# Two subtractions of the expert stage: four column pieces each, or one instruction

**Profile.** How to read it: one execution, slowest core, us unless ns; L and a number is a source line. 1 busy time by engine, 2 the same in 40 slices (tenths; PEclk the granted TensorE clock), 3 DMA queues, 4 the chain that set the end, 5 groups by cost and what they waited for, 6 DMA issues and landing times. The chain is left out here.

```text
span 2872.3 us, 52231 instructions
## 1 busy us (share of the span) xinstructions
PE 2558.1 (89%) x20574; PEld 2157.0 (75%) x20574; DVE 1500.0 (52%) x3917; ACT 1035.0 (36%) x1819; POOL 796.4 (28%) x782
## 2 busy tenths in 40 slices
PE   7984887798866998799999987799999999999969
PEld 6983885686535977799999977677777777777748
DVE  3355444313744323468999945455555555555543
ACT  2112111213622120234444466544444444444431
POOL 0000000000000000001111355477767776776700
PEclk9986998897876999999999999899999999999989
DMA  3210000532202220145555534799999999999922
GB/s 119 82 35 21 4 4 18 172 98 65 70 28 67 74 88 30 59 153 179 183 185 184 166 139 175 279 373 365 352 353 350 361 361 347 357 355 361 340 100 70
DMA packets 206892, 511.27 MB, mean 178 GB/s; under 512 B 31938, under 2 KB 99010, under 8 KB 205186
## 3 DMA queue, kind: packets, MB, share of 16 engines
q1 hardware_dynamic: 150338, 340.04, 35.0%
q0 software_dynamic: 56320, 167.98, 15.5%
HBM read 463.49 MB, written 48.56 MB: 178 GB/s over the span
## 5 line engine op out<-in xcount | busy, mean ns | idle before, releaser
L2336 POOL TENSOR_TENSOR wide<-wide,sif 128x2048 f32<-128x2048 f32 (+1 forms) x10 | 52.7, 5267 | 1578.5 <-DVE wide L2452 1578.5
L2586 POOL DMA_INDIRECT dots<-dots,place x320 | 317.1, 991 | 189.5 <-issue 84.8
L2590 POOL DMA_INDIRECT v_row<-in_peer_v,expert x320 | 321.1, 1003 | 97.5 <-issue 97.5
L2201 PE MATMUL ps<-h_hi,u_hi 128*128 128x320 f32 x1024 | 321.3, 314 | 10.6 <-DVE u_lo L2358 10.6
L2201 PE MATMUL ps<-h_hi,u_lo 128*128 128x320 f32 x1024 | 317.5, 310 | 0.0
L2201 PE MATMUL ps<-h_lo,u_hi 128*128 128x320 f32 x1024 | 317.4, 310 | 0.0
L2612 PE MATMUL ps<-h_hi,u_hi 128*128 128x256 f32 x1024 | 298.7, 292 | 11.6 <-DVE u_lo L2718 11.6
L2612 PE MATMUL ps<-h_lo,u_hi 128*128 128x256 f32 x1024 | 290.6, 284 | 0.0
L2612 PE MATMUL ps<-h_hi,u_lo 128*128 128x256 f32 x1024 | 290.3, 283 | 0.0
L2726 DVE TENSOR_TENSOR v_lo<-v_raw,v_hi 128x256 fp32r<-128x256 f32 x512 | 183.2, 420 | 172.9 <-ACT v_hi L2670 170.8
L2612 PEld LDWEIGHTS ps<-h_hi,u_hi 128*128 128x128 f32 x1024 | 196.0, 191 | 85.9 <-issue 69.1
(11 more groups left out here) (489 smaller groups left out, 5248.3 us busy)
## 6 DMA issues: line engine op xcount, KB each, us to landing
u_raw<-in_peer_u SPq DMA_DIRECT2D x256, 512.0 KB
v_raw<-in_peer_v SPq DMA_DIRECT2D x128, 512.0 KB
dots<-dots SPq DMA_DIRECT2D x128, 160.0 KB, 1.8
g<-gate_matrix SPq DMA_DIRECT2D x32, 512.0 KB, 8.9
wt<-in_w_in SPq DMA_DIRECT2D x24, 512.0 KB, 3.6
pages<-in_cmp_pages SPq DMA_DIRECT2D x64, 128.0 KB, 2.0
kv_pages<-in_sel_pages SPq DMA_DIRECT2D x64, 128.0 KB, 2.0
wt<-in_w_zg SPq DMA_DIRECT2D x16, 512.0 KB, 3.6
```

Source lines behind the costliest of these rows:

```text
L2201: mm = nc.tensor.matmul(k.bank(j % 2, TX), lhs, r[:, c, TD:T], start=c == 0 and p == 0, stop=c == KD - 1 and p == 2)
L2336: nc.gpsimd.tensor_tensor(hot4, hot4, which, ALU.mult).then_inc(numbered, 1)
L2586: nc.gpsimd.indirect_dma_start(dots[:, s:s + 1], None, dots_flat, bass.IndirectOffsetOnAxis(f.place[:, s:s + 1], 0)).then_inc(d_got[s % SL ...
L2590: nc.gpsimd.indirect_dma_start(v_row(s), None, v_rows, bass.IndirectOffsetOnAxis(f.expert[:, s:s + 1], 0)).then_inc(v_got[s % SLOTS], 16)
```

**Old kernel.**

- median of 3 runs (lowest to highest): 2874.12 us (2872.01 to 2880.55)
- the profiled execution's own time, its span: 2874.12 us, 2872.3 us
- mean granted TensorE clock: 0.936
- window 2300 to 2500 us: TensorE busy: 200.00 us, granted clock 1.00
- the same window: VectorE, ScalarE, GpSimd busy: 103.40, 98.18, 139.63 us
- the same window: DMA share, rate: 0.97, 353 GB/s
- idle of GpSimd before an indirect DMA, released by TensorE's mix: 76.1 us in 41 times

**Task.**

```python
def peer_ffn(h, lp):
    ...
        cv, ci = lax.top_k(cand, PEER_TOPK)
        ...
        e = i1 * N_KEYS + i2
        gate = jax.nn.softmax(cv, -1)
        act = jax.nn.gelu(jnp.einsum('td,thkd->thk', hb, lp['peer_u'][e]).astype(jnp.float32))
        return jnp.einsum('thk,thkd->td', (gate * act).astype(hb.dtype), lp['peer_v'][e])
```

**Change tried.** The constant `PIECES` and the loops over it go. `u_lo` and `v_lo` are each made by one instruction over 128 x 1024 elements in place of four over 128 x 256. What is computed, the waits and the signals are the same; the signal came from the last piece and comes from the one instruction now.

```diff
--- before.py
+++ after.py
@@ -60,7 +60,6 @@
 BT = 4
 NB = TX // BT
 SLOTS = 12
-PIECES = 4
 EPS = 1e-6
 GN_EPS = 64e-5
 DECAY = float(np.exp(-0.5))
@@ -2713,19 +2712,13 @@
         def _(dve):
             def part_u(j):
                 dve.wait_ge(u_rounded, j + 1)
-                for q in range(PIECES):
-                    own = slice(q * KD // PIECES, (q + 1) * KD // PIECES)
-                    last = nc.vector.tensor_tensor(u_lo[:, j % 2, own], u_raw[:, (NT + j) % RU, own],
-                                                   u_hi[:, j % 2, own].bitcast(F32), ALU.subtract)
-                last.then_inc(u_parted, 1)
+                nc.vector.tensor_tensor(u_lo[:, j % 2], u_raw[:, (NT + j) % RU], u_hi[:, j % 2].bitcast(F32),
+                                        ALU.subtract).then_inc(u_parted, 1)
 
             def part_v(j):
                 dve.wait_ge(v_rounded, j + 1)
-                for q in range(PIECES):
-                    own = slice(q * D_MODEL // PIECES, (q + 1) * D_MODEL // PIECES)
-                    last = nc.vector.tensor_tensor(v_lo[:, j % 2, own], v_raw[:, j % RV, own],
-                                                   v_hi[:, j % 2, own].bitcast(F32), ALU.subtract)
-                last.then_inc(v_parted, 1)
+                nc.vector.tensor_tensor(v_lo[:, j % 2], v_raw[:, j % RV], v_hi[:, j % 2].bitcast(F32),
+                                        ALU.subtract).then_inc(v_parted, 1)
 
             def weigh(j):
                 dve.wait_ge(gelued, j + 1)
```

**After the run.** The changed kernel takes 2903.84 us (median of 4 runs, 2898.58 to 2907.0); the kernel before, run on the same chips, 2875.77 us (4 runs, 2872.01 to 2880.55). The medians lie 28 us apart: the changed kernel is slower. The direction was as forecast, the size was less than half of the 62 us.

A forecast was written before the change was run, and what follows sets the result against it. The prediction took GpSimd, at 7.5 to 7.7 us a step, to overtake TensorE's 7.07; over 128 steps that adds 55 to 80 us, taken as 62, to about 2874 us, giving 2936 us, range 2873 to 2968.

The forecast's parts named there:

- the 62 us: Expert stage: added time taken from 55 to 80 us, as 128 steps each run 0.43 to 0.63 us over TensorE's pace.
- TensorE set the pace, and VectorE's saving brings nothing: Expert stage: TensorE needs 7.07 us a step; VectorE's saving, about 0.2 us a tile, is worth only 0.2 us at the start.
- A DMA waits until the VectorE instruction then running gives way: GpSimd's indirect DMAs: wait under 0.34 us with four pieces, up to 1.20 us with one instruction, 0.6 on average.
- one read of the index column: In each indirect DMA of GpSimd: the supposed access that waits until the current VectorE instruction ends; no separate size given.
- GpSimd's time a step: Five indirect DMAs a step: 6.5 us before; after, 6.25 + 2 x (0.6 to 0.72) + 0.05, 7.5 to 7.7 us.
- The strongest other outcome named, that the slack covers the waits: GpSimd's 76.1 us of stage slack absorb the waits; time stays about 2874 us; chance of within 0.3% was 0.15.

**Why the direction was right and the size wrong.**

**The cause.** The change makes GpSimd the engine that sets the pace of the expert stage. One subtraction over 1024 columns holds back an indirect DMA issued meanwhile until it gives way, up to 1.0 us, where a piece of 256 columns held it back by 0.26 us at most. Summed over the stage's 640 indirect DMAs, GpSimd's waits (what each DMA took above the 0.943 us of an undisturbed one) rose from 34.9 to 137.5 us, and from its first to its last DMA it now takes 935.5 us instead of 896.6. The kernel went from 2875.8 to 2903.8 us. Shown by three comparisons: with only one of the two subtractions long the time stayed at 2875.4 and 2878.2 us; with both long but half of the indirect DMAs taken away the time was 2881.1 us, against 2881.7 us for the same with pieces; and with a further long subtraction right beside one of the two in every step, which made VectorE busy for 140 us more but hardly raised what the DMAs waited in all, it was 2908.8 us, about that of the changed kernel.

**TensorE set the pace, and VectorE's saving brings nothing: right.** VectorE's busy time fell by 56.5 us and no run became faster by it. With two pieces each the kernel took 0.9992 (0.9981 to 1.0003) of the time before.

**A DMA waits until the VectorE instruction then running gives way: borne out.** A DMA that began 0.12 us into a long subtraction took 1.92 us instead of 0.94; where two long ones stood in a row, the DMA got in between them. When the prediction took this for one read of the index column, it was an inference, and no run shows what exactly is blocked. The Trainium skill ("SBUF — State Buffer", section "SBUF: two separate sides") states that a VectorE instruction with two SBUF inputs and a GpSimd instruction that reads SBUF take turns: whichever starts first keeps the shared port pair for its whole length, and the other fully blocks. The trace agrees that the DMA waits, with 1.92 us against 0.94, and nearly agrees on how long: the wait ends 1.10 us after the start of a subtraction whose record lasts 1.23 us. The same page (section "Who interferes with whom") reports that `tensor_tensor` did not stall DMAs, and infers that writing descriptors isn't in its way. For indirect DMAs this case measured otherwise: 137.5 us of waits in 640 of them.

**GpSimd's time a step: the term that was mis-sized.** The prediction put 1.25 to 1.49 us of waits into each of the 128 steps; the trace has 137.5 / 128 = 1.07. Two factors make it up. The mean wait of a caught DMA was taken as 0.6 to 0.72 us and was 0.55. The 0.6 is half of the 1.20 us that the shortest such instruction lasts, but the wait ends after 1.10 us; for the 0.72 the prediction names no row. And every long instruction was counted as catching one; 243 of 256 did. So a step took GpSimd 935.5 / 128 = 7.31 us and not 7.5 to 7.7.

**Why a miss of a fifth in one term more than doubled the forecast.** The 62 us forecast stand for 1.30 us of waits a step, where 1.07 were measured. What counts is only what goes beyond the 7.07 us that TensorE needs for a step: 7.31 - 7.07 = 0.24 us a step, 31 us in all, against the 0.43 to 0.63 (55 to 80 us) of the prediction. An excess of 0.2 to 0.4 us is small in a term of 7.3 and as large as the difference of 0.24 itself. The profiled executions add up: GpSimd waits 102.6 us more; 76.1 us of idle time for free slots are gone; 12.4 us of issue (the 0.30 us ahead of each DMA) that lay inside this idle time now show. That is 102.6 - 76.1 + 12.4 = 38.9 us from its first to its last DMA. From the start of the last DMA to the last weight load of the dense part it took 21.4 us before and 12.1 us after, 9.3 us less, since TensorE now has less left to do when GpSimd is done. That leaves 29.6 us, against 28 us between the medians.

**The strongest other outcome named, that the slack covers the waits: wrong for both changes together, right for each alone.** With `u_lo` alone long GpSimd still idled 63 us for free slots, with `v_lo` alone 29.5 us.

**What stays open.** How much a long instruction costs depends on where the DMAs fall in it: a DMA held back by one waited 0.29 us on average with `u_lo` alone long, 0.41 us with `v_lo` alone, 0.55 us in the changed kernel (134.5 us over 243 DMAs), and 0.75 us for `v_lo` with half of the DMAs. The step's rhythm sets that; it was measured here and not derived.

**What to carry to other kernels.**

Fewer, longer VectorE instructions save VectorE time, but each can hold back an indirect DMA of GpSimd for nearly its whole length; where GpSimd is near the pace of the stage, cut them into pieces, of which two sufficed here. Before merging, set GpSimd's busy and issue time plus the new waits against the pace of the limiting engine: below it the waits were free here, and above it what went beyond it added to the time. Where a forecast is the difference of two nearly equal stage times, an error of a few per cent in either decides its size.

**What the runs showed of the hardware.**

An indirect DMA of GpSimd begun inside a subtraction over 1024 columns ended about 2.04 us after the subtraction's start, wherever in its first 1.10 us it began: 1.10 us of waiting at most, then the 0.943 us of an undisturbed DMA. The reverse did not show in the durations: in the changed kernel the 196 long subtractions that began while an indirect DMA was running took 1.226 us on average, the other 60 took 1.229.

Two long subtractions in a row held back a DMA hardly more than one does: GpSimd gets in between them, though VectorE never idles there. The 128 added instructions raised the waits of 640 DMAs only from 137.5 to 145.0 us, and the longest DMA only from 1.96 to 1.98 us. And the DMAs can lock to the rhythm of the step: with half of the DMAs left out, 78 of the others began inside `v_lo`, 73 of these 0.33 to 0.34 us after its start, and waited 57.7 us, 0.74 us each, above the 0.55 us (half of 1.10) that DMAs falling evenly would show.
